# A hybrid layer on 8 cores: the last turned softmax tile, the third tile's turn and the sample's conv change their places

### What is the reference?

```python
def mixer_layer(x, ctx_a, ctx_b, mk, mv, g_norm, w_in, w_conv_a, b_conv_a, w_conv_b, b_conv_b, ln_g, ln_b, w_out):
    h = rmsnorm(x, g_norm)                      # x: (.., 1024)
    proj = h @ w_in                             # 1024 -> 3200 columns
...
    bg_a, cg_a, v_a, z_a, a_b, g_b, z_b, q_x, z_x = parts
    conv_a, new_ctx_a = causal_dwconv(ctx_a, cg_a * v_a, w_conv_a, b_conv_a)      # 3 taps, 384 channels
    out_a = bg_a * conv_a * jax.nn.silu(z_a)
    u_b = a_b * jax.nn.sigmoid(g_b)
    conv_b, new_ctx_b = causal_dwconv(ctx_b, u_b, w_conv_b, b_conv_b)             # 31 taps, 384 channels
    out_b = jax.nn.silu(layernorm(conv_b, ln_g, ln_b)) * jax.nn.silu(z_b)
    q = q_x.reshape(bsz, slen, N_XHEADS, XHEAD_DIM)                               # 4 heads of 64
    out_x = cross_attn(q, mk, mv) * jax.nn.silu(z_x)                              # softmax over 256 memory rows
    mixed = jnp.concatenate([out_a, out_b, out_x], axis=-1)
    return x + mixed @ w_out, new_ctx_a, new_ctx_b
# afterwards y = rmsnorm(result, g_final), for the prompt and for the sample
```

### What was edited?

On TensorE, the sample's conv stands between the two q projections of block 2 instead of behind both, and the third softmax tile is turned behind the projection `bg` in all four blocks (before: ahead of it in blocks 1 and 2). On VectorE, in blocks 0 and 3, the last turned tile is copied inside `conv_a(b, 0)`, between the three taps and the gate, instead of behind the layer norm's variance.

```diff
--- before.py
+++ after.py
@@ -650,9 +650,10 @@
                     project(b, "ab", 2)
                 if b != 1:
                     project(b, "q", 0)
-                    project(b, "q", 1)
                 if b == SB + 1:
                     conv_s()
+                if b != 1:
+                    project(b, "q", 1)
                 if b != 1:
                     project(b, "zx", 0)
                 if b == 0:
@@ -708,11 +709,8 @@
                 project(b, "za", 0)
                 if g0 is not None:
                     weighted_s(g0)
-                if b in (1, 2):
-                    turn_p(b, 2)
                 project(b, "bg", 0)
-                if b in (0, 3):
-                    turn_p(b, 2)
+                turn_p(b, 2)
                 ln_stats(b)
                 if g0 is not None:
                     heads_s(g0)
@@ -1161,6 +1159,8 @@
                     on.wait_ge(v_self, n)
                     n = step(dve.scalar_tensor_tensor(out=acc[:], in0=bv[:, k:k + 512], scalar=cst[:, C_WCA + 3 * j + k:C_WCA + 3 * j + k + 1],
                                                       in1=acc[:], op0=ALU.mult, op1=ALU.add))
+                if j == 0 and b in (0, 3):
+                    turned_p(b, 3)
                 if j != 1:
                     gate_a_out(b, j)
                 on.wait_ge(v_self, n)
@@ -1409,7 +1409,8 @@
                 if b:
                     on.wait_ge(*full("lnm", b - 1))
                 ln_var(lnt, v_lnvar, bank_of("lnst", b)[:, 0:8].rearrange("p (t w) -> p t w", w=2))
-                turned_p(b, 3)
+                if b in (1, 2):
+                    turned_p(b, 3)
                 if g0 is not None:
                     attn_out_s(g0)
                 if b == 1:
```

### What did one profiled run look like?

How to read it: one execution, slowest core, us unless ns; L and a number is a source line. 1 busy time by engine, 2 the same in 40 slices (tenths; PEclk the granted TensorE clock), 3 DMA queues, 4 the chain that set the end, 5 groups by cost and what they waited for, 6 DMA issues and landing times.

```text
span 351.7 us, 7399 instructions; the slowest of 8 cores (344.5 to 351.7 us)
## 1 busy us (share of the span) xinstructions
PE 324.9 (92%) x2454; PEld 165.1 (47%) x2454; DVE 238.4 (68%) x468; ACT 163.2 (46%) x352; POOL 58.1 (17%) x111
## 2 busy tenths in 40 slices
PE   7799899999899959979999999889999999989991
PEld 2454485545444414535844554345444444445440
DVE  0717299458896647968897815596986703879984
ACT  3654471595142378245334153981522326931251
POOL 2363141200121230030023031011002200000021
PEclk9999999999999989989999999999999999999997
DMA  6999999999979999993001989999000279800024
GB/s 166 315 336 328 289 306 203 166 191 149 155 150 246 239 225 258 261 226 124 4 7 24 209 185 181 252 279 220 2 1 18 73 147 298 248 3 2 0 119 179
DMA packets 27604, 59.64 MB, mean 170 GB/s; under 512 B 3264, under 2 KB 13632, under 8 KB 27552
## 3 DMA queue, kind: packets, MB, share of 16 engines
q1 hardware_dynamic: 21456, 47.64, 48.4%
q0 software_dynamic: 5248, 10.84, 20.0%
q10 hardware_dynamic: 864, 0.69, 0.9%
HBM read 57.30 MB, written 12.32 MB: 198 GB/s over the span
## 4 chain that ended last, share of the span: by engine, by line
PE 70%; DMA 14%; DVE 6%; issue 4%; SPq 3%; ACT 1%; POOL 1%; DVEq 0%; POOLq 0%; ACTq 0%
PE pb L437 35%; PE pb L522 16%; PE pb L447 6%; DMA stg<-w_in 6%; DMA u<-ud 5%; DMA xpr<-xp 4%; PE pb L548 2%; SPq L412 2%; PE pb L467 2%; PE pb L424 1%; PE pb L478 1%; PE pb L458 1%; PE pb L500 1%; DVE hT L1076 1%; PE pb L557 1%
## 5 line engine op out<-in xcount | busy, mean ns | idle before, releaser
L437 PE MATMUL pb<-hT,win 128*128 128x512 bf16 (+1 forms) x832 | 183.2, 373 | 2.2 <-DVE win L1082 1.1
L437 PEld LDWEIGHTS pb<-hT,win 128*128 128x128 bf16 x832 | 78.7, 98 | 92.3 <-issue 13.0
L522 PE MATMUL pb<-wout,u 128*128 128x512 bf16 x256 | 56.2, 379 | 0.3 <-DVE sza L1152 0.3
L522 PEld LDWEIGHTS pb<-wout,u 128*128 128x128 bf16 x256 | 24.9, 98 | 29.9 <-issue 0.5
L1107 DVE TENSOR_REDUCE nmx<-pb 128x2 f32<-128x512 f32 x32 | 20.6, 685 | 25.4 <-PE pb L458 25.4
L879 ACT ACTIVATE yq<-stg 128x1024 bf16<-128x1024 f32 x16 | 16.9, 1057 | 39.2 <-DVE stg L1222 39.1
L848 ACT ACTIVATE p<-pb,nmx 128x256 bf16<-128x256 f32 x64 | 29.8, 498 | 5.9 <-DVE nmx L1107 5.8
L447 PE MATMUL pb<-u,w 128*32 128x512 bf16 x384 | 24.3, 397 | 5.3 <-DMA u<-ud 5.3
L1222 DVE TENSOR_TENSOR stg<-stg,pb 128x512 f32<-128x512 f32 x32 | 21.1, 684 | 8.8 <-PE pb L522 8.8
L1213 DVE SCALAR_TENSOR_TENSOR stg<-stg,rs,gfin 128x1024 f32<-128x1024 f32 (+1 forms) x17 | 20.7, 1221 | 7.2 <-POOL rs L1472 6.8
L775 ACT ACTIVATE xh<-xpr 128x1024 bf16<-128x1024 f32 x13 | 13.7, 1053 | 16.0 <-DMA xpr<-xp 14.9
(11 more groups left out here) (164 smaller groups left out, 404.5 us busy)
## 6 DMA issues: line engine op xcount, KB each, us to landing
stg<-xp SPq DMA_DIRECT2D x16, 512.0 KB, 7.3
yp<-stg SPq DMA_DIRECT2D x15, 512.0 KB, 9.5
stg<-w_in SPq DMA_DIRECT2D x13, 512.0 KB, 11.4
xpr<-xp SPq DMA_DIRECT2D x12, 512.0 KB, 9.9
u<-ud SPq DMA_DIRECT2D x27, 135.0 KB, 6.7
win<-w_in POOLq DMA_DIRECT2D x3, 1024.0 KB, 15.9
stg<-w_mem SPq DMA_DIRECT2D x4, 512.0 KB, 17.4
wout<-w_out POOLq DMA_DIRECT2D x1, 2048.0 KB, 34.6
```

The costliest lines, as they stand in the source:

```text
L437: i = pe.matmul(p[:, cols], lhsT=win[:, c, k, :], rhs=hT[b % 2][:, k, cols], start=(k == 0), stop=(k == 7))
L522: i = pe.matmul(banks[t, half][:], lhsT=o[:, k, t * 128:(t + 1) * 128], rhs=wout[:, k, half * 512:(half + 1) * 512], start=(k == 0), stop= ...
```

### How fast was the old version?

| | before |
|---|---|
| median of 3 runs | 355.21 us (352.58 to 356.04) |
| the profiled execution's own time | 353.25 us |
| its span on the slowest core | 351.7 us (cores: 344.5 to 351.7) |
| TensorE (PE) busy | 324.9 us, 92% |
| VectorE (DVE) busy | 238.4 us, 68% |
| ScalarE (ACT) busy | 163.2 us, 46% |
| GpSimd (POOL) busy | 58.1 us, 17% |
| chain of waits, by engine | PE 70%, DMA 14%, DVE 6%, issue 4% |

### What did the forecast say?

The prediction took TensorE to bound the kernel where the change acts, so only its waits could be won. Its terms, 1.6 + 1.0 + 0.6 = 3.2 us less, gave 352.0 us, range 349.5 to 355.0.

### What happened to the run time?

Slower: a run takes 0.51% more time than it did.

The changed kernel took 357.01 us (median of 20 runs) beside 355.24 us for the kernel before in the same job; the ratio is 1.0051, with a 95% interval of 1.0028 to 1.0075. It is slower by half a per cent, where 3.2 us less were forecast. All ratios in this document are of the fast runs of one job and not of its two medians: in some executions of any of these kernels the cores of one die show a lower granted clock, and the time is longer (400.73 us in one of the 20). On the page of its profiled execution the busy times hardly differ from before (PE 326.2 us, DVE 237.9 us, ACT 162.6 us), so the loss is in waits and in the clock.

A forecast was written before the change was run, and what follows sets the result against it.

The forecast's parts named there:

- The conv moved one projection earlier: Block 2: the sample's conv one projection earlier shortens the next conv's input wait, at most 0.9 us; 0.6 us counted.
- The buffer freed 1.7 us earlier: Block 2: the sample's conv frees the conv buffer about 1.7 us earlier, for a conv that waited 1.21 us for input.
- Third tile turned behind `bg` in block 2: Block 2: a projection of some 1.8 us covers the 1.2 us wait for VectorE's scaling; 1.0 us counted.
- Last copy ahead of the gate, with 0.3 us given back: Blocks 0 and 3: the 1.1 us wait goes in each, 0.3 us a block given back; 1.6 us for both.
- Block 1: Third tile's move saves 0.7 us, but the next transpose's 2.2 us wait for ScalarE, held by an x load, grows; nothing counted.
- The way to slower that was named: VectorE becomes last input of normalization and output projection, earlier loads collide: about 358 us; slower by over 1%: chance 0.09.

### Why was the prediction wrong?

The prediction was 352.0 us, faster by 3.2 us; the change made the kernel slower, by a ratio of 1.0051. Main cause: the sample's conv ahead of the second q projection made TensorE stand still for 2.0 us, on all eight cores, at the sample's layer-norm sums, and on some cores its clock then fell. That move alone gave 1.0069 (1.0034 to 1.0104), 2.4 us of 353.6 us. With the move kept but ScalarE copying the second q projection behind its squares of x and its reads of the conv's result, the kernel took 0.9942 of the time before (0.9910 to 0.9974).

Point by point:

- **The conv moved one projection earlier: counted as 0.6 us won, measured 2.4 us lost.** This is the step that failed. It looked at what the conv frees (the buffer of the next conv's input) and not at what the projection behind it feeds. ScalarE copies that projection ahead of two squares of x and ahead of its first read of the sample's conv, in a fixed order, so that read began 2.9 us later (213.05 against 210.14) although the conv began 0.5 us earlier. TensorE came to the sums on its old schedule and waited 2.0 us; it had waited 0.2 to 0.6 us. The 0.6 us did not come either: with ScalarE's copy moved as well, the stretch from ahead of the sample's conv to the weighted sums took 43.9 us, as much as with the conv put back.
- **The clock, which the prediction did not mention.** On three of eight cores in the profiled execution the granted clock was 0.91 from 204 to 224 us, where it had been 1.00, and on the slowest core the projection behind the pause took 3.31 us instead of 1.89 us. With the pause filled by a projection computed twice, no core's clock fell in that stretch, and the kernel stood at 0.9996 (0.9968 to 1.0023) instead of 1.0051. The stretch took 1.7 us more on every core by the pause and 1.7 us more again where the clock fell; the time is that of the slowest core.
- **The buffer freed 1.7 us earlier, so that the loads into it start earlier: it was not the only condition.** Those loads also wait for block 2's own conv input to be written to DRAM. In the changed kernel, on its slowest core, the first of these writes was issued at 199.70 us and took 12.3 us to land, so the loads were issued at 212.09 us, 3.5 us behind the end of the sample's conv (208.55). In the kernel before they were issued at 210.18 us, 1.2 us behind the conv (208.95); the trace there has no landing for the first write, and the second landed at 209.9 us. With the conv's move alone the write had landed at 204.8 us, the loads were issued right behind the conv (205.43 against 205.29), and still nothing was won, as TensorE arrived late for another reason. Besides, only two of the eight cores of the kernel before waited for this input in block 2 (1.4 and 1.7 us in all), the slowest among them.
- **Third tile turned behind `bg` in block 2: counted 1.0 us, measured 1.1 us** (from the sample's scores to the weighted sums 24.0 us for 25.1 us). Right in mechanism and size.
- **Last copy ahead of the gate, with 0.3 us given back: counted 0.8 us in block 0 and 0.8 us in block 3.** In block 3 the wait went (21.6 us for 22.8 us from the scores to the weighted sums) and 0.6 us came back at the end, twice what was allowed for it: from the start of the last output projections to the end it took 25.5 or 25.6 us for 25.0 us in every kernel with this move. With the tile moves of blocks 2 and 3 alone the kernel took 0.9944 of the time before (0.9911 to 0.9976), 2.0 us less, where these terms make 1.8 us and the stretches 1.7 us. In block 0 the wait went too, but no gain reached the end: with the moves of blocks 0 and 1 alone the ratio was 1.0016 (0.9978 to 1.0053).
- **Block 1: counted nothing.** The rule used there, that a wait saved in front of a wait for a load only makes the second grow, was right, and it should have been put to block 0 too, whose gain runs into the same load: the transpose's wait for ScalarE grew from 1.1 to 2.2 us in the mean over the cores with these moves alone. The rule left out that a grown wait can also bring the clock down: behind this one the next stretch took 5.3 to 6.9 us instead of 4.0 us on 4 of 8 cores with these moves alone and on 1 of 8 before.
- **The way to slower that was named** (VectorE late for normalization and output projection, about 358 us) came near in its time (357.01 us) and was wrong in its cause: with the conv put back and all tile moves kept the ratio was 0.9982 (0.9945 to 1.0019).

### What carries over to other kernels?

When two pieces of work change places on one engine, list the readers of both on every other engine and where they stand in those engines' own order: the piece that goes back may hold up, through a queue that takes its work in the written order, the readers of the piece that came forward. Then move the readers as well; here one 0.6 us copy in ScalarE's program decided between 1.0051 and 0.9942. And follow each saved wait to the next wait that a transfer ends: what is saved ahead of it counts only if the transfer starts earlier too. Before counting on a buffer that comes free earlier, list everything else that its next load waits for; here that was a write of 12.3 us.

### What did the runs show of the hardware that was not expected?

- A pause of 2.0 us on a TensorE that is otherwise busy was enough to bring the granted clock down, but not on every core: on 3 of 8 in the changed kernel's profiled execution and on 2 of 8 with the conv's move alone, with the same wait on all. Filling it with 1.75 us of useless matmuls made the kernel faster (1.0051 to 0.9996).
- The same happened in block 1 behind waits of 2.1 to 4.5 us: the stretch behind them took 4.0 us at a granted clock of 1.00 and 5.3 to 6.9 us where it fell, on 20 of 40 profiled cores of the kernels that have the tile moves in blocks 0 and 1 and on 1 of 24 of the others. Here too the same length of wait did not decide it: 2.4 us were followed by a lower clock on one core and by full clock on another.
- Two loads of x of 512 KB, issued at 104.8 and 134.1 us in the changed kernel, took 20.84 and 15.74 us to land, in stretches in which the DMA engines' mean share was full (1.04 from 104 to 126 us at 243 GB/s, and 1.04 from 134 to 150 us at 260 GB/s); the median of such loads over this kernel was 11.4 us. A write of 128 KB issued at 199.70 us took 12.3 us.
